# Three-pass output projections, a tail on VectorE alone, and an earlier load of the first norm's rows

**Profile.** The page is one execution under the profiler, slowest core; times in us unless marked ns, Lnnn a source line. Parts: engine busy times, 40 slices in busy tenths (PEclk is TensorE's granted clock), DMA queues, the critical chain, the costliest instruction groups (busy, mean ns, idle before and its releaser), DMA issues.

```text
span 1291.3 us, 17107 instructions
## 1 busy us (share of the span) xinstructions
PE 1206.7 (93%) x5976; PEld 524.9 (41%) x5977; DVE 563.7 (44%) x1075; ACT 256.1 (20%) x404; POOL 158.6 (12%) x95
## 2 busy tenths in 40 slices
PE   5999999989999999989999999999999999999991
PEld 2688886633333333333333333333333333333330
DVE  0406915863443343333443443433444434434457
ACT  1523210242121211111111211212111212111121
POOL 0456552035200000000000000000000000000024
PEclk9899999969999999999999999999999999999995
DMA  9866697369999999999996999997899999699961
GB/s 340 313 249 263 248 301 248 108 255 419 403 426 427 425 427 426 425 425 426 426 408 275 427 426 426 428 426 321 361 427 428 425 428 425 263 416 428 425 262 41
DMA packets 54781, 466.33 MB, mean 361 GB/s; under 512 B 5512, under 2 KB 5672, under 8 KB 18634
## 3 DMA queue, kind: packets, MB, share of 16 engines
q1 hardware_dynamic: 52809, 460.11, 86.7%
q0 software_dynamic: 1952, 5.97, 1.4%
HBM read 464.29 MB, written 1.77 MB: 361 GB/s over the span
## 4 chain that ended last, share of the span: by engine, by line
PE 64%; DMA 24%; DVE 8%; ACT 1%; issue 1%; POOL 1%; SPq 0%; DVEq 0%; ACTq 0%; POOLq 0%
PE bank L911 27%; DMA ring<-in_w_up 22%; PE bank L945 13%; PE bank L696 8%; PE bank L887 3%; PE bank L747 3%; DMA ring<-in_w_ada 2%; PE bank L811 2%; PE bank L682 2%; PE bank L638 1%; DVE front L1428 1%; PE bank L936 1%; ACT front L1102 1%; PE bank L764 1%; POOL front L548 1%
## 5 line engine op out<-in xcount | busy, mean ns | idle before, releaser
L911 PE MATMUL bank<-ring,front 128*64 128x512 f32 x2240 | 506.4, 598 | 21.6 <-DMA ring<-in_w_up 21.6
L911 PEld LDWEIGHTS bank<-ring,front 128*64 128x64 f32 x2240 | 153.1, 137 | 317.0 <-issue 269.8
L945 PE MATMUL bank<-ring,front 128*64 128x512 f32 x1120 | 251.3, 602 | 7.3 <-ACT front L1102 7.3
L1401 DVE TENSOR_TENSOR front<-front,bank 128x512 f32<-128x512 f32 (+1 forms) x210 | 143.9, 685 | 60.2 <-PE bank L887 34.4
L1362 DVE TENSOR_TENSOR O_parts<-bank,O_parts 64x512 fp32r<-64x512 f32 x70 | 48.2, 689 | 235.9 <-ACT O_parts L1062 231.4
L945 PEld LDWEIGHTS bank<-ring,front 128*64 128x64 f32 x1120 | 78.1, 138 | 156.4 <-issue 142.4
L1099 ACT ACTIVATE front<-front 128x256 f32<-128x256 f32 x70 | 29.3, 418 | 503.9 <-DVE front L1419 503.9
L580 POOL TENSOR_TENSOR parts_home<-front 128x1024 f32<-128x1024 f32 (+1 forms) x2 | 5.1, 2572 | 918.8 <-DVE onehot_T L1442 918.8
L1419 DVE TENSOR_SCALAR front<-bank 128x256 f32<-128x256 f32 x70 | 29.7, 425 | 164.0 <-PE bank L911 162.8
L887 PE MATMUL bank<-O_parts,onehot_T 128*128 128x512 f32 x216 | 81.0, 453 | 10.9 <-DVE front L1467 6.5
L1062 ACT ACTIVATE O_parts<-bank 64x512 fp32r<-64x512 f32 x70 | 41.5, 593 | 238.6 <-PE bank L945 237.7
(11 more groups left out here) (221 smaller groups left out, 882.5 us busy)
## 6 DMA issues: line engine op xcount, KB each, us to landing
ring<-in_w_up SPq DMA_DIRECT2D x128, 2048.0 KB, 18.5
ring<-in_w_down SPq DMA_DIRECT2D x128, 1024.0 KB, 17.7
ring<-in_w_ada SPq DMA_DIRECT2D x12, 2048.0 KB, 11.9
ring<-in_w_in SPq DMA_DIRECT2D x7, 2048.0 KB, 7.7
ring<-in_w_o SPq DMA_DIRECT2D x2, 2048.0 KB, 20.9
hx<-in_x_prompt SPq DMA_DIRECT2D x2, 1024.0 KB, 8.0
ring<-in_w_in SPq DMA_DIRECT2D x4, 512.0 KB, 22.0
ring<-in_w_out_a SPq DMA_DIRECT2D x1, 2048.0 KB, 7.3
```

What stands on the lines that cost most here:

```text
L911: last = mm(bank[B_UP[j]][64 * h:64 * h + 64, :], x_T[:, (c % 2) * 2 + b, 64 * (c // 2):64 * (c // 2) + 64], w[:, :, at:at + 256], start=F ...
L945: last = mm(bank[B_DOWN][64 * h:64 * h + 64, :], act_T[:, 2 * j + b, 64 * hh:64 * hh + 64], expert_chunk_at(UP_CHUNKS + m)[:, b * 1024 + h ...
L1401: signal(TT(Y[0:r, 2 * t + h, :], Y[0:r, 2 * t + h, :], bank[b][0:r, :], ALU.add), bank_free[b], value)
```

**Starting point.**

| what | before |
|---|---|
| median of 3 runs | 1293.59 us (1293.54 to 1293.62) |
| the profiled execution | 1293.1 us, span 1291.3 us |
| PE busy | 1206.7 us (93%) |
| DVE busy | 563.7 us (44%) |
| ACT busy | 256.1 us (20%) |
| POOL busy | 158.6 us (12%) |
| DMA | 466.33 MB, mean 361 GB/s |
| chain that ended last | PE 64%, DMA 24%, DVE 8% |

**Computes.**

```python
u = x * (1 + scale1) + shift1
b_g, c_g, xa, xp, g_a, g_b = split(u @ w_in)
y_a = (b_g * conv(c_g * xa)) @ w_out_a                # 512 -> 1024
y_b = (group_matmul(pool(xp), w_pool) * ls_pool) @ w_out_b   # 512 -> 1024
merged = sigmoid(g_a) * y_a + sigmoid(g_b) * y_b
h = layer_norm(ALPHA * x + gate1 * (merged @ w_o), ln1_g, ln1_b)
v = h * (1 + scale2) + shift2
f = moe_ffn(v, ...)          # router, top 4 of 32, clamped SwiGLU, weights w_up and w_down
y = layer_norm(ALPHA * h + gate2 * f, ln2_g, ln2_b)
```

**Modification.**

1. out_a and out_b run in three passes as the input projection does: ScalarE rounds their weights into slots 2 and 3 and rounds their inputs, GpSimd and VectorE make the remainders. So w_o takes slots 2 and 0; its first half is asked for once out_a is done, behind the rows of slots 5 and 1 and behind x, and the first w_up chunk once out_b is done.
2. ScalarE takes over a part of the splitting of b_up, and the clearing of Y.
3. GpSimd asks for the first norm's rows for h behind out_b, not after the routing.
4. The tail: VectorE multiplies the sums by gate2 and adds h within the last round, takes all of the second norm, and the last 64 rows are laid out as 128 half rows; SyncE stores y.

```diff
+SPLIT_N = IN_N + (OUTA_N, OUTB_N)
+FRONT_SLOT = (0, 1, 2, 3, 4, 5, 0, 1, 4, 1, 5, 1, 0, 1, 4, 1, 5, 1, 0, 1, 4, 1, 2, 0)
 HIGH_SLOT = (2, 3)
 ROW_SLOT = (5, 1)
-EXPERT_SLOT = (0, 4, 2, 3, 5, 1)
+EXPERT_SLOT = (3, 4, 2, 0, 5, 1)
...
-                if n in O_N:
-                    wait_chunk_read(sp, IN_N[6 + O_N.index(n)])
+                if n == O_N[0]:
+                    wait_full(sp, "out_a7")
...
             wait_full(sp, LAST_PROJ)
             x_rows_in()
+            o_chunk(0)
             o_chunk(1)
...
+                elif s == HIGH_SLOT[1]:
+                    wait_full(sp, "out_b7")
...
+            def store_outputs():
+
+                outs = (o["y_p"][0, 0:P], o["y_p"][0, P:2 * P])
+                for t in range(2):
+                    sp.wait_ge(y_ready, t + 1)
+                    sp.dma_start(outs[t], out_rows[:, t, :]).then_inc(y_stored, 16)
+                sp.wait_ge(y_ready, 3)
+                y_s = o["y_s"].rearrange("s t d -> (s t) d")
+                for h in range(2):
+                    sp.dma_start(y_s[:, h * 512:(h + 1) * 512], out_rows[NS_TOK * h:NS_TOK * (h + 1), 2, 0:512]).then_inc(y_stored, 16)
+                sp.wait_ge(y_stored, 16 * 4)
...
+            def low_of_weights(i):
+
+                slot = front_slot(SPLIT_N[i])
                 for q in range(4):
                     pool.wait_ge(w_high_ready, 4 * (i - 1) + q + 1)
                     part = slice(q * 1024, (q + 1) * 1024)
                     pool.tensor_tensor(ring_parts[:, slot, part], ring[:, slot, part],
                                        ring_parts[:, HIGH_SLOT[i % 2], part].bitcast(F32), ALU.subtract).then_inc(w_low_ready, 1)
+
+            for i in range(1, 9):
+                low_of_weights(i)
...
+            low_of_weights(9)
...
+            wait_full(pool, "out_b7")
+            pool.dma_start(norm1_rows[:, 0, :], a["ln1_g"][0].partition_broadcast(P)).then_inc(norm1_again, 16)
+            pool.dma_start(norm1_rows[:, 1, :], a["ln1_b"][0].partition_broadcast(P)).then_inc(norm1_again, 16)
...
-            pool.dma_start(norm1_rows[:, 0, :], a["ln1_g"][0].partition_broadcast(P)).then_inc(norm1_again, 16)
-            pool.dma_start(norm1_rows[:, 1, :], a["ln1_b"][0].partition_broadcast(P)).then_inc(norm1_again, 16)
...
-            for i, t in enumerate((1, 2)):
-                r = ROWS[t]
-                gate2 = tail_rows[0:r, (t // 2) * D:(t // 2 + 1) * D]
-                pool.tensor_tensor(out_rows[0:r, t, :], Y[0:r, 2 * t:2 * t + 2, :].rearrange("p h d -> p (h d)"), gate2,
-                                   ALU.mult).then_inc(gated_ready, 1)
-                pool.wait_ge(gated_ready, i + 1)
-                pool.tensor_tensor(out_rows[0:r, t, :], out_rows[0:r, t, :], hx[0:r, t, :], ALU.add).then_inc(sum_ready, 1)
...
-                row = out_rows[:, t, :]
-                pool.wait_ge(row_normed, 4 + t)
-                pool.tensor_tensor(row, row, tail_rows[:, 2 * D:3 * D], ALU.mult).then_inc(h_step, 1)
-                pool.wait_ge(h_step, 7 + 2 * t)
-                pool.tensor_tensor(row, row, tail_rows[:, 3 * D:], ALU.add).then_inc(h_step, 1)
-                pool.wait_ge(h_step, 8 + 2 * t)
-                pool.dma_start(outs[t], row).then_inc(out_stored, 16)
-            pool.wait_ge(y_ready, 1)
-            pool.dma_start(outs[2], out_rows[0:NS_TOK, 2, :]).then_inc(out_stored, 16)
...
-            def out(name, w, y, ms):
-
-                for m in ms:
+            def out(i, name, y):
+
+                weights = lambda slot: ring_parts[:, slot, :].rearrange("p (k m) -> p k m", k=4)
+                high, low = weights(HIGH_SLOT[i % 2]), weights(front_slot(SPLIT_N[i]))
+                pe.wait_ge(w_high_ready, 4 * i)
+                pe.wait_ge(y_low_ready, 4 * (i - 7))
+                passes = ((high, y[0]), (high, y[1]), (low, y[0]))
+                for m in range(8):
                     ps = take(f"{name}{m}")
-                    for k in range(4):
-                        last = mm(ps[:, 0:NT], w[:, k, m * P:(m + 1) * P], y[:, k, :], start=k == 0, stop=k == 3)
+                    for n, (w, rhs) in enumerate(passes):
+                        for k in range(4):
+                            if m == 0 and n == 2:
+                                pe.wait_ge(w_low_ready, 4 * (i - 1) + k + 1)
+                            last = mm(ps[:, 0:NT], w[:, k, m * P:(m + 1) * P], rhs[:, k, :], start=n == 0 and k == 0, stop=n == 2 and k == 3)
                     done(f"{name}{m}", last)
 
-            pe.wait_ge(conv_ready, 4)
-            out("out_a", chunk(OUTA_N).rearrange("p (k m) -> p k m", k=4), y_in_T, range(8))
-            for g in range(4):
-                wait_read(pe, f"pool{g}")
-            out("out_b", chunk(OUTB_N).rearrange("p (k m) -> p k m", k=4), yg_T, range(8))
+            out(8, "out_a", y_parts[0])
+            out(9, "out_b", y_parts[1])
...
-            for t in range(3):
+            for t in range(2):
                 combine(G, t)
+            pe.wait_ge(bank_free[B_C[0]], front_uses(B_C[0]) + PER_ROUND[B_C[0]] * G + 2)
+            for h in range(2):
+                last = mm(bank[B_C[0]][NS_TOK * h:NS_TOK * (h + 1), :], onehot_T[:, 2 * P:NT].bitcast(F32),
+                          O_parts[:, h, :].bitcast(F32), start=True, stop=True)
+            last.then_inc(bank_full[B_C[0]], 1)
...
-                n = IN_N[i]
+                n = SPLIT_N[i]
...
-                if i + 2 < 8:
+                if i + 2 < 10:
...
                     split_high(i + 2)
                 if i in (3, 7):
                     mod_copy(i // 4 + 1)
...
+                    wait_full(act, "pool3")
+                    for k in range(4):
+                        act.wait_ge(conv_ready, k + 1)
+                        AF(y_parts[0][0][:, k, :], y_in_T[:, k, :], ACT.Copy).then_inc(y_high_ready, 1)
+                    for k in range(4):
+                        wait_read(act, f"pool{k}")
+                        AF(y_parts[1][0][:, k, :], yg_T[:, k, :], ACT.Copy).then_inc(y_high_ready, 1)
...
+            AF(Y[:, 1:6, :], zero.unsqueeze(2).to_broadcast([P, 5, 512]), ACT.Copy).then_inc(sums_cleared, 1)
...
-                if i == 0:
-                    step(v.memset(Y[:, 1:6, :], 0.0))
...
+            def gate_and_add_h(t):
+
+                r = ROWS[t]
+                rows = Y[0:r, 2 * t:2 * t + 2, :].rearrange("p h d -> p (h d)")
+                sum_up(TT(rows, rows, gate2(t), ALU.mult))
+                if t < 2:
+                    sum_up(TT(rows, rows, hx[0:r, t, :], ALU.add))
+                else:
+                    for h in (1, 0):
+                        sum_up(TT(Y[r * h:r * h + r, 4, :], Y[0:r, 4 + h, :], hx[0:r, 2, h * 512:(h + 1) * 512], ALU.add))
...
                 add_up(g, 0)
+                after_sum(0)
...
+            low_of_result(final, bank[B_DOWN])
             dve.wait_ge(tail_landed, 16 * (3 + NSEQ))
             dve.wait_ge(h_ready, 3)
+            round_work(final, after_sum=gate_and_add_h)
...
+            def gated(t, h):
+
+                b = B_C[h]
+                value = G * PER_ROUND[b] + (front_uses(b) + t + 1)
+                dve.wait_ge(bank_full[b], value)
+                gates = gate2(t)[:, h * 512:(h + 1) * 512] if t < 2 else tail_rows[:, D:D + 512]
+                signal(TT(share[:, h, :], bank[b][:, :], gates, ALU.mult), bank_free[b], value)
+
+            for t in range(2):
+                row = out_rows[:, t, :]
                 for h in range(2):
-                    i, b = 2 * t + h, B_C[h]
-                    value = G * PER_ROUND[b] + (front_uses(b) + t + 1)
-                    dve.wait_ge(bank_full[b], value)
-                    signal(TT(Y[0:r, i, :], bank[b][0:r, :], gate2(t, h), ALU.mult), bank_free[b], value)
-                    share = Y[0:r, i, :]
-                    half = out_rows[0:r, t, h * 512:(h + 1) * 512]
-                    step(TT(half, half, share, ALU.add))
-                    step(v.bn_stats(stats[0:r, 6 * h:6 * h + 6], half))
-                if t < 2:
-                    normalise(r)
-                    shift_for_act(r)
-
-            r, row = ROWS[2], out_rows[0:ROWS[2], 2, :]
-            normalise(r, meanwhile=lambda: step(STT(row, row, aggr[0:r, 0:1], tail_rows[0:r, 2 * D:3 * D], ALU.subtract, ALU.mult)))
-            signal(STT(row, row, rstd[0:r, :], tail_rows[0:r, 3 * D:], ALU.mult, ALU.add), y_ready, 1)
+                    gated(t, h)
+                    half = row[:, h * 512:(h + 1) * 512]
+                    step(TT(half, Y[:, 2 * t + h, :], share[:, h, :], ALU.add))
+                    step(v.bn_stats(stats[:, 6 * h:6 * h + 6], half))
+                normalise(P, meanwhile=lambda: step(STT(row, row, aggr[:, 0:1], tail_rows[:, 2 * D:3 * D], ALU.subtract, ALU.mult)))
+                signal(STT(row, row, rstd, tail_rows[:, 3 * D:], ALU.mult, ALU.add), y_ready, t + 1)
+
+            pair = out_rows[:, 2, 0:512]
```

(160 more changed lines are left out.)

5 lines of the change are left out of this document (removed).

**Predicted.** The prediction took the front, where PE runs out_a and out_b and hands over to w_o, and VectorE's tail to set the end: 1.0 + 1.2 + 1.3 + 5.4 = 8.9 us saved, so 1284.7 us, range 1278.5 to 1289.5 us.

**After the run.** Slower: a run takes 0.69% more time than it did.

The changed kernel takes 1300.98 us (median of 4 runs, 1300.3 to 1301.59) against 1293.57 us for the kernel before on the same chip: 7.4 us slower, ratio 1.0069, 95% interval 1.0056 to 1.0081. The profiled execution took 1300.71 us, its span is 1298.9 us against 1291.3 us. On the chips of the experiments the kernel before itself spread from 1287.46 to 1295.95 us, so each experiment is compared with the runs of before on its own chip, and the stages are read from the traces.

What follows compares the result with a forecast made beforehand.

Steps and rivals of the forecast that it cites:

- Three passes save 6.5 us of PE: Front, out_a and out_b: three passes take 28.1 us on PE instead of 34.65 us for plain products, 6.5 us less.
- w_o would land near 212 us and leave 1 us of the saving: Front: w_o, asked for after out_a, lands near 212 us, PE being ready at 208; 1 us of 6.5 is kept.
- the slower ending: Front and tail: w_o lands near 223 us, PE's clock falls, the tail gains half: 1298 us; chance of slower 0.04.
- The step that put the start of the modulation's and the first norm's rows 4 us later: Front: broadcast rows start some 4 us later because ScalarE splits out_b's weights before copying the last modulation.
- Clearing Y off VectorE gives 1.2 us: First norm: its last piece starts at once on VectorE, saving 1.2 us of 2.19.
- Taking the 1 MB of norm rows for h out of the weight stream gives 1.3 us: Start of the weight stream, full from there on: one MB of norm rows less saves an estimated 1.3 us.
- The tail saves 5.4 us: After the last down product: VectorE's work ends 3.4 us earlier and SyncE's store saves 2 us, 5.4 us together.

**Why the prediction was wrong.**

The main cause of the measured outcome: the change opened two delays of about the same size that outweigh the gain of its tail. PE's first product with w_o came 6.2 us later after the start of the output projections, because w_o landed late, and the first round of experts grew by 6.3 us, because GpSimd's work on h now ran at the same time as VectorE's activation. The tail gave 5.6 us back. With the rows for h asked for late again the kernel took 1291.2 us against 1292.4 us before on the same chip, with the output projections plain again 1291.4 us, and with both put back 1284.9 us; the change took 1301.0 us against 1293.6 us. The forecast was 1284.7 us, with a chance of 0.04 that the kernel would be slower.

- **Three passes save 6.5 us of PE: right.** out_a and out_b took 28.4 us (178.10 to 206.49 us) instead of 34.6, so they saved 6.2.
- **w_o would land near 212 us and leave 1 us of the saving: the mechanism was right, its size wrong.** The second half of w_o landed at 218.7 us and PE started on it at 218.83 us, after a wait of 12.34 us, so this term was -6.2 us, not +1. The prediction took w_o's own 4.2 MB at the 373 GB/s of one window behind the broadcast rows, and left x, 1.25 MB, out of the sum; what stood in front, rows and x, moved at 178 to 303 GB/s from 190 to 205 us with the transfer engines full. Asking for w_o ahead of x cut the wait to 6.53 us. The rows for h stood in the way too: with them late the wait was 9.56 us; with them early it was 12.34 us, and 11.61 us in the kernel that has them early and only holds the work on h. They had been named only in the sentence on the slower ending, and should have been in the sum. The step that put the start of the modulation's and the first norm's rows 4 us later was too large: they were asked for 4.5 us after PE's start on out_a (182.58 us) instead of 2.7 us (181.93 us), 1.8 us later. The Trainium skill, page "DMA: Bandwidth & Descriptors", section "Queues, rings and completion order", says that what one issuer asks for is consumed in ring order on each engine and that an engine goes round between rows of rings; by that rule x, asked for by SyncE ahead of w_o, is taken up before it, and the rows that GpSimd asks for share the engines with it. Both runs agree, with their waits of 6.53 and 9.56 us.
- **Clearing Y off VectorE gives 1.2 us: right where it was forecast, but covered in the change.** With plain projections VectorE began the last piece of the first norm 34.99 us after PE's first product with w_o (249.33 and 214.34 us), before 36.16 us (249.98 and 213.82 us): 1.17 us. From that product to GpSimd's first remainder of v it took 64.5 and 65.8 us in the two kernels with plain projections, against 66.4 before. In the changed kernel it took 66.5 us: after the wait PE's granted clock was at 0.50, and the first 32 matmul records with w_o took 15.81 us instead of 13.90, which is more than the gain.
- **Taking the 1 MB of norm rows for h out of the weight stream gives 1.3 us: wrong in sign, the step that failed most.** The prediction followed the rows as bytes and did not ask what their landing lets start; no run shows the 1.3 us, and asking for the rows early cost 8.6 us in all, 6.3 of them in the first round. GpSimd waited for them; with the rows there it began on h at 298.03 us, in the middle of the first round's activation, and not at 308.18 us as before, when that activation was over. VectorE's four products there took 2.4 to 2.6 us instead of 0.4 and 0.7. With the rows early but the work on h held for one round, the stretch from GpSimd's first remainder of v to the first down product was back from 26.14 to 19.85 us. The Trainium skill, page "SBUF — State Buffer", section "SBUF: two separate sides", says that a VectorE instruction with two SBUF inputs and a GpSimd one that reads SBUF hold the same pair of ports one at a time, each for its whole length. The trace agrees: each of VectorE's four products of two SBUF operands ended 0.3 to 0.5 us after the GpSimd instruction of 2.3 to 2.4 us beside it, while its clamps, which read PSUM, kept to 0.42 us.
- **The tail saves 5.4 us: right, in part by luck.** From the last down product to the end it took 35.56 us instead of 41.15, and 35.2 to 35.6 us in all runs with it. Of the 5.6 us VectorE's earlier end gave 2.8 (3.4 were forecast) and the shorter way from there to the end 2.8 (2 were forecast for the store). The products that VectorE took over into the last round fitted into its waits there all but 0.33 us, which PE waited for it.
- **The way to the slower ending** that the prediction named, a late w_o with a falling clock, did occur, with w_o at 219 us (223 in the prediction) and a full gain in the tail. By itself it does not make the loss: with the work on h held for one round, so that the late w_o alone was left, the kernel was 2.7 us slower than before on its chip, not 7.4. The slowed first round was not in the prediction at all; that the 1298 us given for this ending lie near the measured 1301 us is luck.

That w_o is late was shown through what stands in front of it. What holds the broadcast rows to 178 to 303 GB/s while the transfer engines are full was not tried, and how much of the wait the 1.8 us of later rows make was not separated.

**What to carry to other kernels.**

When a transfer is moved earlier, follow what its landing releases: the cost can lie not in the bytes but in an engine that now starts beside another one that shares its ports, and a round that nothing else covers is the worst place for it. When a change makes a buffer come free later, the request that reuses it queues behind all that is already asked for; price it by the rate of just those transfers, and put what is needed first in front. Three parts in one change can hide each other: here a gain of 7.5 us was in it all along.

**What was unexpected of the hardware.**

The same meeting of GpSimd and VectorE cost 6.3 us in the first round of experts and, where it fell into the second, nothing that stands out of the spread. Windows of the kernel before, and then of the changed kernel, show the difference (us from the start of the span, then busy us and instructions of PE, its weight loads, VectorE, ScalarE and GpSimd, the granted clock, the share of the transfer engines, GB/s):

```profile
305.00:310.00 5.00, 5.00 (x28) 1.77 (x26) 0.61 (x1) 1.19 (x3) 1.82 (x1) 1.00 0.99 412
310.00:315.00 5.00, 5.00 (x25) 1.60 (x22) 2.29 (x4) 1.27 (x1) 4.75 (x4) 1.00 1.02 429
```

```profile
305.00:310.00 5.00, 0.44 (x2) 0.44 (x3) 4.82 (x3) 0.00 (x0) 4.83 (x3) 0.50 0.77 331
310.00:315.00 5.00, 5.00 (x18) 2.27 (x18) 2.80 (x4) 1.20 (x2) 4.84 (x3) 0.53 0.00 0
```

In the first round of the changed kernel the transfers run dry: the next weights need slots that the delayed down products free, and from 310 to 315 us nothing moves (0 GB/s, where it was 429). In both kernels SyncE asks for the next weights 3.7 us after the first down product began, at 303.74 us before and at 315.16 us in the change. The stream did not make up for the pause: the stretch from the first to the last round was 951.89 us, against 950.10 before.

In the second round of the kernel with plain output projections and the rows for h late, two products were stretched in the same way (2.31 and 2.64 us) and PE waited 3.87 us for VectorE, but the transfer engines stayed at a share of 1.01, and the stretch from the first to the last round was 950.58 us. Two kernels in which GpSimd's work on h was over before the second round's products took 949.74 and 951.56 us for it. The kernel before is no clean measure here, since its second round met GpSimd too, more mildly (products of 1.27 and 1.32 us).
